# Weight blocks rounded once into the SBUF ring and stored from it, K transposed as bf16, in a hybrid attention and convolution layer

**Profile.** One profiled execution on the slowest core, in us unless ns is written; L12 is line 12 of the kernel. 1 busy time (PEld: TensorE's weight loads), 2 busy tenths in 40 slices (PEclk: granted clock), 3 DMA queues, 4 the chain that ended last, 5 costly groups with the idle time before them and its releaser, 6 DMA issues.

```text
span 4514.3 us, 74722 instructions; the slowest of 8 cores (4466.0 to 4514.3 us)
## 1 busy us (share of the span) xinstructions
PE 3973.9 (88%) x23205; PEld 1702.1 (38%) x23205; DVE 1547.5 (34%) x2574; ACT 1698.8 (38%) x2723; POOL 1862.6 (41%) x2674
## 2 busy tenths in 40 slices
PE   4724898999999999989689789999999999998988
PEld 1311343434343343433334344444443434343333
DVE  1311534343324242331422343534252424223232
ACT  0210324253535446365022232434354453735610
POOL 1400635353434536345143434545444452634524
PEclk8756799999999999999789799999999999999999
DMA  9999573535344351533644765544443526144143
GB/s 163 160 145 158 122 209 121 184 113 169 121 143 138 103 178 58 189 82 78 184 125 139 241 192 155 156 154 151 143 150 114 167 83 207 48 145 127 57 149 122
DMA packets 547890, 637.02 MB, mean 141 GB/s; under 512 B 33744, under 2 KB 486420, under 8 KB 547516
## 3 DMA queue, kind: packets, MB, share of 16 engines
q1 hardware_dynamic: 470544, 537.51, 39.1%
q0 software_dynamic: 45776, 54.55, 9.3%
q10 hardware_dynamic: 31200, 40.19, 2.6%
HBM read 608.66 MB, written 96.94 MB: 156 GB/s over the span
## 4 chain that ended last, share of the span: by engine, by line
PE 72%; DMA 11%; issue 5%; ACT 5%; POOL 3%; DVE 3%; another core or an unknown queue 2%; SPq 0%; POOLq 0%; DVEq 0%; ACTq 0%
PE ps L517 69%; DMA wring<-win_b 4%; DMA wring<-wout_b 2%; ACT xpr L797 1%; PE ps L599 1%; DMA wring<-w_ada 1%; ACT h0r L758 1%; DVE xpr L926 1%; POOL xpr L1171 1%; DMA wring<-w_in 1%; DMA wring<-wdn_b 1%; DMA wring<-w_adaf 1%; DMA xpr<-xp 1%; POOL xraw L1152 1%
## 5 line engine op out<-in xcount | busy, mean ns | idle before, releaser
L517 PE MATMUL ps<-hT,wring 128*128 128x512 bf16 (+1 forms) x6528 | 1503.3, 375 | 216.9 <-DMA wring<-win_b 147.6
L797 ACT ACTIVATE xpr<-ps 128x1024 bf16<-128x1024 f32 (+4 forms) x1284 | 1057.9, 873 | 815.5 <-PE ps L517 813.1
L517 PEld LDWEIGHTS ps<-hT,wring 128*128 128x128 bf16 x6528 | 567.6, 99 | 997.9 <-issue 478.1
L517 PE MATMUL ps<-wring,u 128*128 128x512 bf16 x4160 | 918.0, 382 | 13.6 <-DMA wring<-wdn_b 12.0
L1238 POOL TENSOR_TENSOR u<-tmpr 128x512 bf16<-128x512 bf16 (+1 forms) x544 | 551.0, 1017 | 428.1 <-DVE tmpr L934 424.9
L934 DVE TENSOR_SCALAR tmpr<-ps 128x512 bf16<-128x512 f32 (+1 forms) x544 | 354.7, 658 | 1086.8 <-PE ps L517 1081.6
L1160 POOL TENSOR_TENSOR Vs<-rawV,kfac 128x128 bf16<-128x128 bf16 x1284 | 518.4, 416 | 254.5 <-PE ps L517 247.7
L517 PEld LDWEIGHTS ps<-wring,u 128*128 128x128 bf16 x4160 | 405.3, 98 | 505.8 <-issue 43.7
L1152 POOL TENSOR_TENSOR xraw<-xraw,tmpr 128x512 f32<-128x512 f32 x130 | 162.8, 1281 | 842.9 <-DVE tmpr L886 842.3
L517 PE MATMUL ps<-xpr,Vs 128*64 128x512 bf16 (+4 forms) x2568 | 462.2, 361 | 28.5 <-POOL Vs L1160 11.8
L517 PE MATMUL ps<-xpr,kfacB 128*64 128x512 bf16 (+4 forms) x2568 | 444.6, 350 | 0.0
(11 more groups left out here) (122 smaller groups left out, 2706.5 us busy)
## 6 DMA issues: line engine op xcount, KB each, us to landing
wring<-wup_b SPq DMA_DIRECT2D x136, 1024.0 KB, 5.6
wring<-wdn_b SPq DMA_DIRECT2D x136, 1024.0 KB, 5.9
wring<-win_b SPq DMA_DIRECT2D x96, 1024.0 KB, 7.7
wring<-wout_b SPq DMA_DIRECT2D x34, 1024.0 KB, 12.8
xpr<-xp SPq DMA_DIRECT2D x64, 512.0 KB, 6.3
xpr<-xp SPq DMA_DIRECT2D x128, 256.0 KB, 6.6
yp<-xraw SPq DMA_DIRECT2D x64, 512.0 KB, 5.8
kp<-u ACTq DMA_DIRECT2D x64, 256.0 KB, 6.6
```

Source lines behind the costliest of these rows:

```text
L517: return e.matmul(out, lhsT=lhsT, rhs=rhs, start=start, stop=stop, skip_group_check=True)
L797: e.activation(Pr[0:TWk, a % 4, :, c0:W], psum[0:TWk, b:b + 2, c0:W], AF.Exp, scale=ATT_SCALE).then_inc(s_P, 1)
```

**Timings so far.**

| what | before |
|---|---|
| time, median of 3 (4524.7 to 4593.27) | 4525.86 us |
| the profiled execution's own time | 4515.84 us |
| span of its slowest core | 4514.3 us |
| TensorE (PE) busy in that span | 3973.9 us, 88% |
| VectorE, ScalarE, Pool busy | 1547.5, 1698.8, 1862.6 us |
| PE busy on the 256 K transposes of 128 x 128, f32 | 38.8 us |
| PE busy on the 1024 transposes of the norm's rows, 128 x 128, bf16 | 79.2 us |
| mean granted TensorE clock of the 8 cores | 0.931 to 0.943 |

**Reference program.**

```python
def run_layer(x, c, w_ada, b_ada, g1, g2, w_in, b_f, w_conv, g_att, g_conv, w_out, w_up, w_down,
              attend, conv_prev):
    sh1, sc1, gt1, sh2, sc2, gt2 = jnp.split(jax.nn.silu(c) @ w_ada + b_ada, 6, axis=-1)
    h = modulate(rmsnorm(x, g1), sh1, sc1)
    q, k, v, logf, bg, u = mix_inputs(h, w_in, b_f)
    att = attend(q, k, v, logf)
    cv, conv_state = short_conv(u, conv_prev, w_conv)
    merged = jnp.concatenate([rmsnorm(att, g_att), rmsnorm(bg * cv, g_conv)], axis=-1)
    x = x + gt1[:, None, :] * (merged @ w_out)
    h = modulate(rmsnorm(x, g2), sh2, sc2)
    x = x + gt2[:, None, :] * (jnp.square(jax.nn.relu(h @ w_up)) @ w_down)
    return x, k, v, logf, conv_state
```

**Change tried.** The plan of the ring marks the blocks that are rounded on their way in: the adaLN ones, the six input projection blocks of group 0, and the sixteen MLP blocks of group 0. All but the adaLN ones are "kept": once such a block has landed, SyncE stores its slot to `wscr` in HBM, laid out by partition, and every later use of the same weights is loaded from there. The whole-matrix casts of w_in, w_up and w_down are gone. A slot whose block is kept may be loaded anew only after its store. The MLP blocks of group 0 are issued by Pool within its iteration 1 (three of them at the end of iteration 0), while SyncE's program stores them in the places where it loaded them before. `wout_b` is laid out by partition too. For K, Pool copies the f32 rows `kst` to `kbf`, bf16, in the second half of `h0r`, and TensorE transposes those against the bf16 identity instead of the f32 rows; `ssq`'s scratch writes stay in the first half for the final norm.

```diff
@@ -94,6 +93,7 @@
         self.ring = 0
         self.step0, self.tri0, self.off0, self.fac0 = {}, {}, {}, {}
         self.blocks, self.block_of = [], {}
+        self.cast, self.kept, self.landed, self.stored = [], [], [], []
         self.order = {}
         NG = len(groups)
         n = ntri = noff = nfac = 0
...
@@ -193,8 +193,18 @@
             self.count[bank] += 1
     def block(self, key, last_use):
-        self.block_of[key] = len(self.blocks)
+        n = len(self.blocks)
+        cast = key[0] == "ada" or key[0] in "quckvb" and key[1] == 0 or key[0] in ("up", "dn") and key[1] == 0
+        kept = cast and key[0] != "ada"
+        self.block_of[key] = n
         self.blocks.append((key, last_use))
+        self.cast.append(cast)
+        self.kept.append(kept)
+        self.landed.append(sum(self.cast[m] == cast for m in range(n % 3, n + 1, 3)))
+        self.stored.append(sum(self.kept[m] for m in range(n % 3, n + 1, 3)))
 def build_program(cfg):
...
@@ -248,11 +258,9 @@
     lfs = dout("lfs", [T, NH])
     convs = dout("convs", [2, CONV])
-    win_b = dscr("win_b", [D, PROJ], BF16)
-    wout_b = dscr("wout_b", [3, D, D], BF16)
+    wscr = dscr("wscr", [22, 128, 4096], BF16)
+    wout_b = dscr("wout_b", [3, 2, 128, 4096], BF16)
     modd = dscr("modd", [4, 8 * D], F32)
-    wup_b = dscr("wup_b", [D, DFF], BF16)
-    wdn_b = dscr("wdn_b", [DFF, D], BF16)
     groups = []
...
@@ -340,6 +349,7 @@
     hT = sbuf("hT", [128, 8, GW], BF16)
     h0r = sbuf("h0r", [128, 2 * D], F32)
     h0 = view(h0r, 0, [128, 4, D], BF16)
+    kbf = view(h0r, 4096, [128, 4, ATT], BF16)
     sqa = view(h0r, 0, [128, 4, GW], BF16)
     sqc = sbuf("sqc", [128, 4, GW], BF16)
     mTr = sbuf("mTr", [128, 2 * D], F32)
...
@@ -487,11 +496,36 @@
     def block_in(e, key):
         n = plan.block_of[key]
-        if n < CAST_BLOCKS:
-            e.wait_ge(d_wa[n % 3], 16 * (n // 3 + 1))
+        e.wait_ge((d_wa if plan.cast[n] else d_w)[n % 3], 16 * plan.landed[n])
+        return n % 3
+    def slot_free(e, n):
+        old = plan.blocks[n - 3][1]
+        if old[0] == "dnr":
+            if old[3] < 3:
+                e.wait_ge(s_dnr, 6 * old[1] + 3 * old[2] + old[3] + 1)
+            else:
+                written(e, ("dn", old[1], old[2], groups[old[1]].ntl - 1))
         else:
-            e.wait_ge(d_w[n % 3], 16 * ((n - CAST_BLOCKS) // 3 + 1))
-        return n % 3
+            written(e, old)
+        if plan.kept[n - 3]:
+            e.wait_ge(d_st[n % 3], 16 * plan.stored[n - 3])
+    def weight_source(key):
+        if key[0] == "up":
+            return w_up[:, key[2] * 512:(key[2] + 1) * 512]
+        if key[0] == "dn":
+            return w_down[key[3] * 1024:(key[3] + 1) * 1024, key[2] * 512:(key[2] + 1) * 512]
+        return w_in[:, in_col[key[0]]:in_col[key[0]] + 512]
+    def copy_of(key):
+        if key[0] == "o":
+            return wout_b[groups[key[1]].si, key[2]]
+        first = (key[0], 0) + key[2:]
+        return wscr[sorted(plan.block_of[k] for k in kept_keys).index(plan.block_of[first])]
...
@@ -729,10 +763,10 @@
                     projection_tile("v", C, s, tl)
                     key = ("kt", i, tl)
                     claim(e, key)
-                    e.wait_ge(s_k, ntl0[i] + tl + 1)
+                    e.wait_ge(s_kb, ntl0[i] + tl + 1)
                     for p in range(4):
-                        ins = e.transpose(bank(key)[:, p * 128:p * 128 + TW], kst[0:TW, tl, p * 128:(p + 1) * 128],
-                                          identF[0:TW, 0:TW])
+                        ins = e.transpose(bank(key).bitcast(BF16)[:, p * 128:p * 128 + TW], kbf[0:TW, tl, p * 128:(p + 1) * 128],
+                                          identB[0:TW, 0:TW])
                     filled(ins, key)
             if A is not None:
                 TW = A.TW
...
@@ -755,7 +789,7 @@
         def ssq(src, G, tl, ss, ln, rs, n, s_sq, s_ln, s_rs):
             TW = G.TW
-            e.activation(h0[0:TW, tl, :], src, AF.Square, accum_out=small[0:TW, ss + tl:ss + tl + 1]).then_inc(s_sq, 1)
+            e.activation(h0[0:TW, tl % 2 if ss == SSF else tl, :], src, AF.Square, accum_out=small[0:TW, ss + tl:ss + tl + 1]).then_inc(s_sq, 1)
             e.wait_ge(s_sq, ntl0[G.idx] + tl + 1)
             e.activation(small[0:TW, ln + tl:ln + tl + 1], small[0:TW, ss + tl:ss + tl + 1], AF.Ln, bias=small[0:TW, 0:1],
                          scale=1.0 / n).then_inc(s_ln, 1)
...
@@ -774,7 +808,8 @@
         def wout_out(s_):
             for c in range(8):
                 e.wait_ge(s_fold, 8 * s_ + c + 1)
-                e.dma_start(out=wout_b[s_, c * 128:(c + 1) * 128, :], in_=wob[s_][c]).then_inc(d_wob[s_], 16)
+                e.dma_start(out=wout_b[s_, :, :, c * 512:(c + 1) * 512].rearrange("h p n -> p h n"),
+                            in_=wob[s_][c].rearrange("p (h n) -> p h n", h=2)).then_inc(d_wob[s_], 16)
         e.wait_ge(s_cT, 1)
         e.activation(ctmp[:, :, :], cT[:, :, :], AF.Exp, scale=-1.0).then_inc(s_ce, 1)
...
@@ -1105,7 +1140,7 @@
                     j = j0 + tl
                     written(e, ("kt", i, tl))
                     e.tensor_copy(kT[:, :, j * 128:j * 128 + TW],
-                                  bank(("kt", i, tl)).rearrange("p (a t) -> p a t", t=128)[:, :, 0:TW]).then_inc(s_kT, 1)
+                                  bank(("kt", i, tl)).bitcast(BF16)[:, 0:512].rearrange("p (a t) -> p a t", t=128)[:, :, 0:TW]).then_inc(s_kT, 1)
             if A is not None:
                 TWa = A.TW
                 if it == 0:
...
@@ -1141,9 +1176,6 @@
     def pool_program(e):
-        def cast(dst, src, c0, n, sem_):
-            e.dma_start(out=dst[:, c0:c0 + n], in_=src[:, c0:c0 + n]).then_inc(sem_, 16)
-
         def x2_sums(B, half):
             for tl in range(B.ntl):
                 m = 2 * ntl0[B.idx] + half * B.ntl + tl
...
@@ -1180,11 +1212,11 @@
                 written(e, ("ada", v - 3))
             e.dma_start(out=wring[:, v % 3, :, :], in_=src.rearrange("(c p) n -> p c n", p=128)).then_inc(d_wa[v % 3], 16)
-        def first_block(name):
-
-            n = plan.block_of[name, 0]
-            written(e, plan.blocks[n - 3][1])
-            e.dma_start(out=wring[:, n % 3, :, :], in_=w_in[:, in_col[name]:in_col[name] + 512].rearrange(
+        def first_block(key):
+            n = plan.block_of[key]
+            slot_free(e, n)
+            e.dma_start(out=wring[:, n % 3, :, :], in_=weight_source(key).rearrange(
                 "(c p) n -> p c n", p=128)).then_inc(d_wa[n % 3], 16)
         e.memset(onesF[:, :], 1.0).then_inc(s_misc, 1)
...
@@ -1204,7 +1236,7 @@
             ada_block(v)
         e.dma_start(out=wflb[:, :, :], in_=w_in[:, 3 * ATT:3 * ATT + NH].rearrange("(c p) n -> p c n", p=128)).then_inc(d_wfl, 16)
         for name in "quckv":
-            first_block(name)
+            first_block((name, 0))
         e.wait_ge(s_misc, 5)
         for it in range(-1, NG + 1):
             A, B, C = group(it), group(it - 1), group(it + 1)
...
@@ -1236,14 +1268,13 @@
                         e.wait_ge(s_r, 32 * B.idx + f + 1)
                         r = rbuf[:, (32 * B.idx + f) % 4, 0:B.W]
                         e.tensor_tensor(aT[:, f, 0:B.W], r, r, ALU.mult).then_inc(s_aT, 1)
+                        if it == 1 and f % 4 == 3:
+                            first_block(("up", 0, f // 4 + 3) if f < 20 else ("dn", 0, 0, f // 4 - 5))
                         if waiting is not None:
                             att_squares(A, waiting)
                             waiting = None
                 if waiting is not None:
                     att_squares(A, waiting)
-            if it == 0:
-                for half in range(2):
-                    cast(wdn_b, w_down, half * 512, 512, d_cdn[half])
             if C is not None and C.sample:
                 e.wait_ge(s_pair, 4 * (it + 1))
                 if it == 1:
...
@@ -1261,7 +1292,13 @@
                         e.tensor_tensor(y, y, modb[0:B.TW, 1, :], ALU.add).then_inc(s_y, 1)
             if B is not None:
+                if it == 1:
+                    first_block(("dn", 0, 0, 3))
+                    for oc in range(3):
+                        first_block(("dn", 0, 1, oc))
                 x2_sums(B, 0)
+                if it == 1:
+                    first_block(("dn", 0, 1, 3))
                 x2_sums(B, 1)
             final_shifted((0,))
             if C is not None:
...
@@ -1275,11 +1312,9 @@
                             e.wait_ge(s_ch, 4 * (i - 1) + cc + 1)
                             e.tensor_copy(cu[:, cc, 0:2], chist[:, cc, :]).then_inc(s_cu0, 1)
             if it == -1:
-                first_block("b")
+                first_block(("b", 0))
                 for c in range(8):
                     e.dma_start(out=wo32[c], in_=w_out[c * 128:(c + 1) * 128, :]).then_inc(d_wo, 16)
-                for name in "quckvb":
-                    cast(win_b, w_in, in_col[name], 512, d_cin[name])
             final_shifted((1, 2, 3))
```

(57 more changed lines are left out.)

**Effect.** Run time went down by 2.8%.

| what | before | after |
|---|---|---|
| executions | 4524.7, 4525.86 us | 4398.51, 4398.66, 4404.55 us |
| ratio after / before, 95% interval | | 0.9724 (0.9696 to 0.9753) |
| span of the slowest core in the profile | 4514.3 us (core 7) | 4397.0 us (core 3) |
| PE busy | 3973.9 us, 88% | 3941.2 us, 90% |
| Pool busy | 1862.6 us | 1920.3 us |

The kernel became 2.8% faster. Executions in which one die ran slower are left out of the ratio and of all times.

A forecast was written before the change was run, and what follows sets the result against it. The prediction took TensorE to bound the kernel almost everywhere, except at the start, where the 16 DMA engines are full. Its terms summed as 4526 - 130 + 45 - 19 - 28 = 4394 us, range 4340 to 4465.

The forecast's parts named there:

- The first step: Start, 215 to 475 us: without the whole-matrix casts the stretch takes 130 us instead of 260, minus 130 us.
- The second step: First MLP: its sixteen blocks arrive rounded and are stored, 123 us more engine time, estimated to cost plus 45 us.
- the way in which the prediction said that a clear gain could be missed: First MLP: each slot loads then stores, 346 us instead of 225; loss 121 us, total about 4470 us, no change.
- The third step: K's transposes: 256 in f32 cost 38.8 us, 152 ns each; bf16 ones 77 ns each, so minus 19 us.
- The fourth step: After 760 us: blocks from copies by partition land sooner, halving waits of 45.0 and 12.0 us, minus 28 us.

**Why the prediction came out right, and where its terms were off.**

The time was predicted at 4394 us and measured at 4398.5 to 4404.6, where the kernel before took 4524.7 and 4525.9. The main cause is the one it named: without the casts of whole weight matrices in HBM the DMA engines are free while group 1's projections are made. Between the end of group 0's attention and the begin of iteration 1 (group 1's attention with the first up projection) the kernel takes 83 us instead of 251 (medians over eight cores, as all stretches below). Putting back the casts of w_up and w_down alone, which no matmul of that stretch reads, made it 174 us; putting back w_in's as well, with its copy still laid out by partition, made it 200. With no such cast and all copies laid out by row, nearly as in the kernel before, it took 82: taking the casts away is enough for the whole 167 us.

The first step said that this stretch would lose 130 us: the casts' engine time of 169 us removed, the matmuls' 85 us left with 25 us for x tiles and 20 for ring slots. The direction and the mechanism hold, the size is off twice. The saving was 167 us, because PE's waits for ring blocks there fell to 0.8 us, not 20, and the matmuls shrank as well, from 83 to 64 us on the profiled cores, with the granted clock at 0.87 instead of 0.62. Those are the chip's two levels, 1.2 and 2.4 GHz, mixed over the stretch: before, PE stood idle for two thirds of it. The step also missed that the first stores come into the start: a slot whose block is kept is refilled only after the store, Pool waited 29.7 us for the first one, and group 0's attention ends 23 us later. Net -144 instead of -130.

What no step saw is that the casts and the layout of the copies act together. With all casts still issued, but w_in's and w_out's copies laid out by partition, the stretch took 200 us instead of 251. With the MLP casts only, the kept blocks by row took 202 us and by partition 174. Without any casts the layout makes no difference there (82 against 83). So the layout softens the casts, by 28 to 50 us, and has nothing left to give once they are gone. The prediction took the software queue's engine time for the whole cause, and for this change that holds.

The second step, the first MLP's blocks rounded and stored in flight, was forecast at +45 us and measured +61: from the begin of iteration 1 to group 2's cumulative-sum matmul (which closes the first MLP) 161 us became 222, and 167 with the MLP casts put back. On the profiled cores the down projections grew from 57 to 105 us, while the up projections kept their length only because their matmuls ran at a clock of 0.95 instead of 0.80. The added DMA work was forecast right, 123 us of engine time, and came to 126 (94 us busy before, 220 after). What was mis-sized is the room for it: the prediction counted 95 idle us of the engines in a window of 225 us that reached 51 us past this part, and within the part there were 67. 126 less 67 is 59, nearly the whole 61, and the engines were then busy 220 of 222 us. That each slot is loaded (19 to 33 us) and then stored (11 to 13 us), one after the other, was the way in which the prediction said that a clear gain could be missed. It happened, for the down blocks, but its price of 121 us was worked out as if one slot were filled at a time (16 x 21.6 us), and there are three. With the engines full, the serial slots need not have cost anything of their own. More slots could have helped only by moving loads into the stretch before, where the engines were busy 0.64 of the time; no run tried that.

The third step, K's transposes as bf16 for -19 us, was too large. TensorE's own time on them fell by 14 us, not 19: the estimate of 77 ns for a bf16 transpose was low, these took 24.7 us, 96 ns each. And with f32 transposes put back the groups from group 2's sum to the last one's took 3382.1 us instead of 3375.9, 6 us, within what the cores of the two profiles differ by. The prediction took busy time of the limiting engine for time; whether ring waits took part of it back (48.2 us with f32, 52.0 with bf16) stays open.

The fourth step said that copies by partition would halve the later groups' waits for blocks, -28 us. Those waits fell from 58.8 to 52.0 us (medians), 7 us, and the later groups became 22 us shorter in all. Yet with both copies laid out by row in the changed kernel the waits were 80.6 us and the later groups 30 us longer, on every core more than with the copies by partition. So the layout matters there, but the kernel before, which also read by row, did not pay this price. Its rows lay in the full matrices, a pitch of 2 to 8 KB apart, those of the run side by side in blocks of 1 MB (w_out's as before). Whether the pitch is the reason was not tried.

The terms were -130, +45, -19 and -28, -132 in all; in their places stand -144, +61, -6 and about -16 (what is left of the 22 us without K's 6), -105 in all. Two kernels that read these later groups' blocks from copies laid out alike differed there by 14 us, so the last two terms are known no better than that. One error of 14 us and three of 16, 13 and 12 us point in opposite ways and cancel in part, and the timed executions differ by 127 us, 22 more than these terms add up to. That the forecast total lies within 5 us of that difference is in part luck.

**What to carry to other kernels.**

A cast of a matrix in HBM through the software queue is not free background work: here it took 9.0 us of all sixteen DMA engines per MB, and loads that had nothing to do with it, such as the x tiles of 256 KB, landed after 36.6 us instead of 4.5. Where a block passes through SBUF rounded anyway, store it from there; but add up the DMA engines' time of exactly the stretch into which the work moves, since the first MLP became as long as its DMA work (220 of 222 us), and the engines' idle time behind it did not help. Judge a layout under the load that it will meet: alone it was worth nothing in a stretch in which, beside the casts, it was worth 28 to 50 us. And take a gain apart in more than one order: the layout looked like 50 of 167 us when the casts were put back first, and like nothing when they were left out.

**What the runs showed of the hardware that was not expected.**

- The layout of a block in HBM, 8 KB or 1 KB in a row, changed a 1 MB load's landing from 51.2 to 30.4 us while the software queue held 60% of the engines, at the same share of engine time (30.8 and 30.7%) for the main queue. The other way round, with the main queue's copies by row, the software queue's blocks of w_down landed after 17.4 us instead of 26.6 while the engines were full.
- A bf16 transpose of 128 x 128 shows a mean duration of 219 ns against 273 ns in f32, a ratio of 0.80 and not a half. The Trainium skill, in "TensorE: Matmul & The Clock Gate", section "Part 4: PE-mode transpose", gives about 275 ns for a bf16 one in a kernel's context, most of it access latency; the 219 ns here are below that figure, and that the f32 one is only 54 ns longer fits a cost that lies mostly in latency.
- Rows of 1 KB, most of them side by side in blocks of 1 MB, led to 80.6 us of waits in the later groups, rows of 1 KB at a pitch of 2 KB and more, in the kernel before, to 58.8. This stays open.
